# Seven counting rounds moved ahead of the state scan, and three more weight units split, in a decoder trunk kernel

### What does this kernel compute?

```python
score = jnp.einsum('bth,bths->bts', w_idx, jax.nn.relu(dots)) * IDX_SCALE
top_val, top_idx = lax.top_k(score, topk)          # 256 keys of 2049, for each of 8 samples
...
bu_re = jnp.einsum('bsgw,gpw->bsgp', uf, bb_re)    # state input
_, _, h_re, h_im = lax.associative_scan(s5_combine, (aa_re, aa_im, bu_re, bu_im), axis=1)
...
proj = xn @ w_in                                   # 2048 wide, float32
```

### What does the change do?

Rounds 0 to 6 run between the groups of `s5_in(0, ...)`, with their totals in spare columns of `main[1]`. Units 68, 74 and 80 of each layer become split ones, and their low parts are made by VectorE at turns 9, 15 and 21 of the scan. The high parts of 68, 74, 80 use the same place as those of 65, 71, 77, 83.

```diff
-BESIDE = {59: 2, 60: 0, 63: 1, 65: 2, 66: 0, 69: 1, 71: 2, 72: 0, 75: 1, 77: 2, 78: 0, 81: 1, 83: 2, 84: 0, 87: 2}
+BESIDE = {59: 2, 60: 0, 63: 1, 65: 2, 66: 0, 68: 2, 69: 1, 71: 2, 72: 0, 74: 2, 75: 1, 77: 2, 78: 0, 80: 2, 81: 1, 83: 2, 84: 0,
+          87: 2}
+EARLY = 7
+LOW_AT = {0: 59, 6: 65, 9: 68, 12: 71, 15: 74, 18: 77, 21: 80, 25: 83}
-SPLIT = [*range(10, 56), 59, 65, 71, 77, 83, *LATE, *range(G_GLU, G_END)]
+SPLIT = [*range(10, 56), 59, 65, 68, 71, 74, 77, 80, 83, *LATE, *range(G_GLU, G_END)]
...
                                     w_in_piece(block + at // NT, at % NT, n)
                                     at += n
+                                if half == 0 and v >= 7:
+                                    pe.wait_ge(count_ready, v // 4)
+                                    mm(main[1][:, T:T + 2], same_seq_r[:], n_over_r[:], start=True, stop=True).then_inc(total_ready, 1)
...
+                    pe.wait_ge(bank_free[1], 25 // 4 + 2)
                     s5_in(0, 26, 4)
 
-                    for f in range(28, 44):
-                        for c in range(2):
-                            w_in_unit(f, c)
-                            pe.wait_ge(count_ready, 2 * (f - 28) + c + 1)
-                            mm(side[0][:, 0:2], same_seq_r[:], n_over_r[:], start=True, stop=True).then_inc(total_ready, 1)
-
-                    filled = 2 * 44
+                    for n in range(EARLY, 32):
+                        w_in_unit(28 + (n - EARLY) // 2, (n - EARLY) % 2)
+                        if n == EARLY:
+                            pe.wait_ge(bu_copied, 32)
+                        pe.wait_ge(count_ready, n + 1)
+                        mm(side[0][:, 0:2], same_seq_r[:], n_over_r[:], start=True, stop=True).then_inc(total_ready, 1)
+
+                    filled = 2 * 28 + 32 - EARLY
...
-                    fill(3)
+                    fill(3 + EARLY)
...
-                        total = side[0][:, 0:1]
+                        total = main[1][:, T:T + 1] if n < EARLY else side[0][:, 0:1]
...
-                        if n % 6 == 0 and n <= 24:
-                            lows_to(59 + n)
...
                     lows_to(55)
+                    count_at(score, 0.0)
+                    for n in range(EARLY):
+                        bisect(n)
                     dve.wait_ge(bu_copied, 32)
-                    count_at(score, 0.0)
-                    scan(0, bisect)
+
+                    def beside_scan(turn):
+                        bisect(turn + EARLY)
+                        if turn in LOW_AT:
+                            lows_to(LOW_AT[turn])
+
+                    scan(0, beside_scan)
```

### What did one profiled run look like?

How to read it: one execution, slowest core, us unless ns; L and a number is a source line. 1 busy time by engine, 2 the same in 40 slices (tenths; PEclk the granted TensorE clock), 3 DMA queues, 4 the chain that set the end, 5 groups by cost and what they waited for, 6 DMA issues and landing times. The chain is left out here.

```text
span 3006.3 us, 58601 instructions
## 1 busy us (share of the span) xinstructions
PE 2963.9 (99%) x23480; PEld 2838.4 (94%) x23480; DVE 1965.7 (65%) x3145; ACT 1247.4 (41%) x1745; POOL 254.5 (8%) x239
## 2 busy tenths in 40 slices
PE   8999999999999999999999999999999999999999
PEld 7988888999999999999999887889999999999999
DVE  7669898577665545655576698985776555465653
ACT  4443234444545333334344423344444543333332
POOL 4420001300000000000034200013000000000000
PEclk9999999999999999999999999999999999999999
DMA  7547444655555655556555574456555555555564
GB/s 264 171 154 201 146 147 163 226 176 178 198 182 182 200 169 179 183 182 205 187 201 172 159 199 131 153 172 216 180 185 190 183 182 199 168 182 181 181 207 137
DMA packets 150623, 546.45 MB, mean 182 GB/s; under 512 B 19872, under 2 KB 25632, under 8 KB 149952
## 3 DMA queue, kind: packets, MB, share of 16 engines
q1 hardware_dynamic: 137728, 507.40, 50.4%
q0 software_dynamic: 12096, 35.67, 4.7%
q10 hardware_dynamic: 640, 1.16, 0.1%
HBM read 536.95 MB, written 7.21 MB: 181 GB/s over the span
## 5 line engine op out<-in xcount | busy, mean ns | idle before, releaser
L1847 DVE TENSOR_TENSOR w_ffn_low<-ring_ffn,w_ffn_high 128x1024 fp32r<-128x1024 f32 (+1 forms) x480 | 638.9, 1332 | 456.4 <-ACT w_ffn_high L1351 456.4
L1351 ACT ACTIVATE w_ffn_high<-ring_ffn 128x1024 fp32r<-128x1024 f32 (+1 forms) x480 | 548.1, 1142 | 641.6 <-PE main L1064 640.6
L1062 PE MATMUL main<-x_ffn_high,w_ffn_high 128*128 128x264 f32 x2816 | 791.7, 281 | 0.0
L1063 PE MATMUL main<-x_ffn_low,w_ffn_high 128*128 128x264 f32 x2816 | 791.3, 281 | 0.0
L1064 PE MATMUL main<-x_ffn_high,w_ffn_low 128*128 128x264 f32 x2816 | 791.3, 281 | 0.0
L1062 PEld LDWEIGHTS main<-x_ffn_high,w_ffn_high 128*128 128x128 f32 x2816 | 526.6, 187 | 0.1
L1063 PEld LDWEIGHTS main<-x_ffn_low,w_ffn_high 128*128 128x128 f32 x2816 | 526.6, 187 | 0.1
L1064 PEld LDWEIGHTS main<-x_ffn_high,w_ffn_low 128*128 128x128 f32 x2816 | 526.6, 187 | 0.0
L1062 PE MATMUL main<-hidden_high,w_ffn_high 128*128 128x264 f32 x1408 | 395.6, 281 | 0.0
L1063 PE MATMUL main<-hidden_low,w_ffn_high 128*128 128x264 f32 x1408 | 395.6, 281 | 0.0
L1064 PE MATMUL main<-hidden_high,w_ffn_low 128*128 128x264 f32 x1408 | 395.6, 281 | 0.0
(11 more groups left out here) (375 smaller groups left out, 4785.3 us busy)
## 6 DMA issues: line engine op xcount, KB each, us to landing
ring_ffn<-in_w_up SPq DMA_DIRECT2D x352, 512.0 KB, 3.3
ring<-in_w_in SPq DMA_DIRECT2D x260, 512.0 KB, 3.4
ring_ffn<-in_w_down SPq DMA_DIRECT2D x128, 704.0 KB, 4.1
ring<-in_w_br SPq DMA_DIRECT2D x64, 512.0 KB, 3.4
ring<-in_w_out SPq DMA_DIRECT2D x64, 512.0 KB, 3.3
w_low<-in_w_in POOLq DMA_DIRECT2D x20, 512.0 KB, 7.0
ring<-in_w_glu SPq DMA_DIRECT2D x16, 512.0 KB, 3.3
out_x<-x SPq DMA_DIRECT2D x7, 528.0 KB, 5.9
```

What stands on the lines that cost most here:

```text
L1062: mm(out, wfh[:, slot, w], high[:, kk, :], start=kk == 0, stop=False)
L1063: mm(out, wfh[:, slot, w], low[:, kk, :], start=False, stop=False)
L1351: af(wfh[:, s, 0:cols], ring_ffn[:, s, 0:cols], ACT.Copy).then_inc(high_ready, 1)
L1847: tt(wfl[:, s, 0:cols], ring_ffn[:, s, 0:cols], wfh[:, s, 0:cols].bitcast(F32), ALU.subtract).then_inc(low_ready, 1)
```

### How fast was the old version?

| what | us |
|---|---|
| median of 3 runs | 3007.73 (3007.71 to 3008.23) |
| the profiled execution, its span | 3008.11, 3006.3 |
| TensorE busy, VectorE busy | 2963.9 (99%), 1965.7 (65%) |
| VectorE busy from 212.2 to 319.6 (count rounds of layer 0) | 101.55 of 107.40 |
| a whole unit with its count, after a whole one (matmul of line 820 at 215.87, the next at 219.54) | 3.67 |
| low part added by DMA, issue to landing, median (5.9 to 8.2) | 7.0 |
| matmuls of line 820 before the last count in layer 0: first, last | 212.20, 319.63 |
| VectorE idle before the scan's first matmul total (line 1581, at 212.70) | 2.25 |

### What did the forecast say?

TensorE was taken to bound the kernel almost everywhere, with VectorE pacing it beside the first scan. Per layer 0.1 us lost at the picks and some 0.6 for late DMAs: 3007.7 + 2 x 0.7 = 3009.1 us, range 3004.5 to 3013.0.

### What happened to the run time?

The edit hardly moved the run time (+0.20%).

The changed kernel took 3012.86 us, the median of 14 runs (3009.90 to 3017.87), against 3007.26 us of before (14 runs beside it, 3006.33 to 3008.61): a ratio of 1.0020, 95% interval 1.0012 to 1.0028, 5.6 us slower. The profiled execution took 3012.86 us and has a span of 3011.1 us, 4.8 us more than before.

What follows compares the result with a forecast made beforehand.

Steps and rivals of the forecast that it cites:

- within 0.2%: Whole kernel: the changed time stays within 0.2% of the time before, chance 0.87.
- The early rounds: State input, layer 0: seven rounds of about 1.4 us each fit slots of 2.3 us and cost no wait.
- The seven moved matmuls: Layer 0, before the scan: 0.12 us each, delaying the first unit 0.8 us; with a round 0.4 cheaper, turns run 0.4 later.
- The six shorter units: Three units a layer, 0.64 us shorter each, 3.8 us in all, spent waiting for VectorE's counts beside the scan.
- ten units in 32.8 us: Layer 0, behind the split unit ending at 298.7: they end at 331.5, with VectorE's picks ready at 330.0.
- the DMA low parts of 78, 81 and 84: Beside the scan: ScalarE's delay makes these 7.0 us DMAs land up to a microsecond late, some 0.6 us a layer staying.

### Why was the prediction right or wrong?

The kernel got slower by 5.6 us; 1.4 us was forecast, with "within 0.2%" as the likely outcome, and the time, 3012.86, lies at the upper edge of the range that ended at 3013.0. The measured ratio is 1.0020, just on the line. **The main cause: the three split units in each layer put 3 x 1.14 us of work on VectorE in a stage where VectorE was already busy for 95% of the time and TensorE waits for its counts, and in return shorten only TensorE.** With the seven rounds moved alone the kernel took 3004.6 us, 3.2 less than before; with the splits on top 3012.8. Of these 8.2 us, 2.9 came back when ScalarE was made to take the units whose low parts a DMA adds ahead of those that wait for a place (3009.9 us), and 5.9 more when VectorE's three low parts were left out as well, with TensorE's work unchanged (3004.1 us, 0.6 below the rounds moved alone). Making the parts and not using them, so that the units were multiplied whole, gave 3009.1 us against 3009.9: beside the low parts, the splits' own gain, 3.8 us by TensorE's work, comes to nothing in the medians and to 0.8 and 0.9 us in the stage of the two layers by the traces. Without the low parts it does come through: from the state input to the picks the kernel with split units and no added low parts took 139.0 and 139.2 us, the one with whole units and the rounds moved 141.1. TensorE, too, was busy for 106.1 of 107.4 us there before: with both engines nearly full, 1.14 us more on VectorE cost more than 0.64 us less on TensorE gave.

Point by point:

- *The early rounds fit into the gaps of the state input and cost no wait.* Right: a group of the state input came every 2.32 us with a count in it and every 2.31 without, and VectorE still waited 1.1 us or more in each for TensorE's total.
- *The seven moved matmuls delay the first unit by 0.8 us, so VectorE's turns begin 0.4 us late.* Wrong in size: measured from the state input, the first count beside the scan came only 0.2 us later than before (23.4 against 23.2 us), and the turns began 0.2 us earlier. A small matmul between a group of f32 matmuls and a split unit went into a gap that was there already.
- *The six shorter units are spent waiting for counts.* Right, and the main step of the sum. The count of unit 80 was forecast 109.7 us after the state input's start (298.7) and came after 109.1 to 111.4 in the two layers of the changed kernel's two traces, after 109.0 with ScalarE's order mended, and after 105.8 without the low parts. That the first trace had 110.0 in layer 0, close to the forecast, is in part luck: there TensorE stood behind a late DMA, and VectorE's count was ready at 297.3, 1.0 us before TensorE came to it.
- *Behind unit 80 ten units in 32.8 us, with VectorE ready before TensorE.* Nearly: 34.05 us in layer 0, 0.68 of them one DMA wait, and 33.4 with ScalarE's order mended. There the two terms miss in opposite ways, the count 0.7 us early and the ten units 0.6 us long, so that the stage's 142.4 us against the 142.5 of the forecast is luck in part. VectorE had its picks 3.7 us before TensorE took them (328.7 and 332.4).
- *The high parts of 68, 74 and 80 share one place, so ScalarE makes those behind them later and the DMA low parts of 78, 81 and 84 land late, which costs some 0.6 us a layer.* **This is the step that failed: the mechanism was right, the term too small.** The waits for these DMAs were 4.1 and 4.8 us in the two traces, up to 1.83 us each, and making those parts first took 2.9 us off the kernel (3.4 between executions with a mean clock of 1.000: 3012.2 and 3008.8), where 1.2 had been put in for both layers. In the first trace the DMA of unit 78 was issued at 280.4, 4.8 us later than before, and took 8.1 us, where the forecast had the median of 7.0. The wait of 1.70 us behind it was carried on: TensorE reached the count of unit 80 1.0 us after it was ready. And a wait near 2 us can cost more than itself, as the next point shows.
- *Not in the sum at all: the granted clock.* In the second trace of the changed kernel, TensorE idled from 1785.3 to 1787.1 for a DMA low part, and from 1788.3 to 1791.7 the granted clock was 0.50, 1.2 GHz. The same matmuls followed each other in 0.22 us in place of 0.12, fifteen of them, which cost 1.5 us. In the first trace the same fall stood behind a wait of 2.81 us for the gather of keys, from 2083.6 to 2087.0. Of 25 timed executions of the changed kernel 10 had a mean granted clock of 0.998 or 0.999, of 53 of the kernel before none. But the clock is not the cause of the slowdown: the 8 of the first 14 executions with a mean of 1.000 had a median of 3012.2 us, 4.9 above before; the other 6 lay about 3 us above that.

So of the 4.2 us between the forecast 1.4 and the measured 5.6, the late DMA low parts are 1.7 (2.9 in place of 1.2). 0.6 lies between the two sets of runs of the changed kernel (5.6 and 5.0). The last 1.9 is what the kernel with ScalarE's order mended keeps over its share of the forecast (2.1 for 0.2); 1.1 of it is gone in its executions with a mean clock of 1.000, and 0.8 stays open.

By the Trainium skill, "TensorE: Matmul & The Clock Gate", section "HAM oscillation — how this bites in real kernels", a DMA wait can let the clock gate close again, so that the next matmuls run at the low clock; the second trace agrees, with 3.4 us at 1.2 GHz behind a wait of 1.83 us, while the wait of 1.70 us in the first trace had no fall behind it.

By the Trainium skill, "DMA: Bandwidth & Descriptors", section "Anatomy of one DMA — SWDGE (gpsimd) path", a DMA issued from GpSimd takes about 2.0 us plus its bytes over 436 GB/s; an estimate by that page would be 3.2 us for the 512 KB of a low part. The measurement decides: 6.9 us from issue to landing as the median here, with adding, and beside the weights' own loads.

What stays open: with ScalarE's order mended the stage beside the scan is within 0.2 us of before in both layers, as the counts' arithmetic asks, and yet the median is 2.1 us above before. In its trace 0.7 us lies at the gather of keys of layer 0, and 5 of its 11 executions had a mean clock of 0.999; the other 6 had a median of 3008.8 us, 1.0 above before. Why the gathers of keys, some 250 us behind the change and with the same program around them, land later in some of these kernels (waits of 3 to 4 us in both traces of the changed kernel, 3.4 with the low parts left out, 2.6 with the order mended, but 1.8 with the units whole and 1.7 with the splits alone) was not settled; with the rounds moved alone they did not (2.4 us, against 2.0 before), so it is not the shift as such.

### What carries over to other kernels?

Before work is moved from a busy engine to one with a lower busy share, read the stage and not the page: VectorE was busy 65% of the span but 95% of this stage, and 1.14 us put there cost about 1 us of the kernel, while the 0.64 us taken from TensorE for it brought little or nothing. Test the two halves of a change alone: here one half won 3.2 us and the other lost 8.2. And when a buffer is shared among more users, look at what stands behind the wait for it in program order: a producer that feeds a slow DMA should go ahead of one that must wait for a place.

### What did the runs show of the hardware?

- Idle waits of TensorE of 1.83, 1.96 and 2.81 us (in the changed kernel's second trace, in the one without the added low parts, and in the changed kernel's first) were each followed by 3.4 us at a granted clock of 0.50 (1.2 GHz), which began 1.2 and 1.0 us after work was taken up in the first two and 0.4 us before it in the third; waits of 1.70, 1.71 (the splits alone) and 1.73 us (the changed kernel's second trace) were followed by none. Such a fall adds 1.3 to 1.5 us to the wait itself, by matmuls 0.22 us apart in place of 0.12, and goes some way to explain the wide spread (3009.9 to 3017.9) of a kernel whose predecessor spread over 2.3 us.
- The small matmul of the counts cost 0.01 us in a gap between 32-row f32 matmuls and split units (2.32 us a group against 2.31), where the forecast had put 0.12 us.
